# Starting memory attention inside the stage ahead of it, and loading the output weights in slices

## What was changed

In layer 0 the logits of two prompt tiles, their maxima and the first scaling move ahead of the samples' norm; the last sample tile is turned within memory attention. In layer 1 the logits of tiles 0 and 1 go in behind the first of the four page products (`fs_pv`), with maxima and one scaling between the later ones; the page rows are turned within memory attention. PE's order of turns, keys and values is new. The output weights are loaded in slices of rows instead of halves of columns, each as soon as its part of the buffer is free, and ACT rounds two slices early in layer 0 and all eight in layer 1. In the projection the first half of tile 2 goes ahead of the transposes of tile 0's norm. Lines "..." are cuts.

```diff
+            def output_slices(l, k0, k1):
+                sp.dma_start(wo_v[:, k0:k1, :], cols(w_o[l], 0, D)[:, k0:k1, :]).then_inc(S("wo_in"), 16)
+
+            def mem_keys(l, b0, b1):
+                for b in range(b0, b1):
+                    sp.dma_start(mkc[:, b], cache_mem_k[l, b].rearrange("(t p) h d -> p t (h d)", p=P)) \
+                        .then_inc(S("mk_in"), 16)
+
+            def keys_and_output_weights(l):
+
+                if l == 0:
+                    sp.wait_ge(S("rr"), 2 * ST + RH)
+                    mem_keys(0, 4, DB)
+                    output_slices(0, 0, 3)
+                    output_slices(0, 4, 6)
+                    sp.wait_ge(S("st_out"), 16 * RH)
+                    mem_keys(0, 0, 4)
+                    output_slices(0, 3, 4)
+                    output_slices(0, 6, KD)
+                else:
+                    sp.wait_ge(S("tk_cp"), 2 * NT + FH // 2)
+                    mem_keys(1, 0, 6)
+                    for q in range(3):
+                        sp.wait_ge(S("fs_pv"), q + 1)
+                        sp.wait_ge(S("wo_in"), 64 + 16 * q)
+                        output_slices(1, 3 * q, min(3 * q + 3, KD))
                     sp.wait_ge(S("fs_pv"), DB // 2)
-                else:
-                    sp.wait_ge(S("rr"), 2 * ST + RH)
-                for half in range(2):
-                    sp.dma_start(wo_v[:, :, 512 * half:512 * half + 512], cols(w_o[l], 512 * half, 512 * half + 512)) \
-                        .then_inc(S("wo_in"), 16)
+                    mem_keys(1, 6, DB)
...
-            mem_keys(0)
-            output_weights(0)
+            keys_and_output_weights(0)
...
 
-                for i in range(ST):
-                    turn(i)
-                    if i + 2 < ST:
-                        mem_logits(l, i + 2)
-                    if i == 0:
-                        pe.wait_ge(S("mk_in"), 16 * DB * (l + 1))
-                        pe.wait_ge(S("qmb"), l + 1)
-                    keys(2 * i)
-                    if i == ST - 1:
-                        sample_logits(0)
-                        sample_logits(1)
-                    values(i)
-                    keys(2 * i + 1)
+                turn(0)
+                mem_logits(l, 2)
+                values(0)
+                last_rows()
+                turn(1)
+                mem_logits(l, 3)
+                last_rows_done()
+                pe.sem_inc(S("tok_done"), 1)
+                pe.wait_ge(S("mk_in"), 16 * DB * (l + 1))
+                pe.wait_ge(S("qmb"), l + 1)
+                keys(0)
+                values(1)
+                keys(1)
+                turn(2)
+                keys(2)
+                values(2)
+                keys(3)
+                turn(3)
+                keys(4)
+                sample_logits(0)
+                keys(5)
+                sample_logits(1)
+                values(3)
+                keys(6)
                 sample_logits(2)
+                keys(7)
                 sample_logits(3)
...
                 project_tile(l, 1, (1,))
+                project_tile(l, 2, (0,))
                 cols_of(2 * l + 1, 0)
-                for i in range(2, NT):
+                project_tile(l, 2, (1,))
+                router_tile(l, 0)
+                cols_of(2 * l + 1, 1)
+                for i in range(3, NT):
...
             mem_logits(0, 0)
+            pe.wait_ge(S("rcp"), 2 * ST + RH)
+            mem_logits(0, 1)
             pe.wait_ge(S("rst"), 2 * ST + RH)
-            for i in range(NT):
-                n = ROWS[i]
-                if i == ST:
-                    pe.wait_ge(S("rcp"), 2 * ST + RH)
-                    mem_logits(0, 1)
-                    pe.wait_ge(S("head_sd"), 6)
-                else:
-                    pe.wait_ge(S("gated"), i + 1)
+            for i in range(ST):
+                pe.wait_ge(S("gated"), i + 1)
                 if i >= 2:
                     pe.wait_ge(S("tk_cp"), i - 1)
                 for h in range(RH):
-                    o = 2048 + 1024 * (i % 2) + n * h
-                    last = tr(ps[:, o:o + n], R[0:n, i, P * h:P * h + P], ident[0:n, 0:n])
+                    o = 2048 + 1024 * (i % 2) + P * h
+                    last = tr(ps[:, o:o + P], R[:, i, P * h:P * h + P], ident)
                 last.then_inc(S("tk_mm"), 1)
-            pe.wait_ge(S("tk_cp"), NT)
-            pe.sem_inc(S("tok_done"), 1)
-            mem_attention(0)
+            pe.wait_ge(S("tk_cp"), ST)
+
+            def sample_rows_turned():
+                pe.wait_ge(S("head_sd"), 6)
+                for h in range(RH):
+                    last = tr(bank(7, NS * h, NS * h + NS), R[0:NS, ST, P * h:P * h + P], ident[0:NS, 0:NS])
+                last.then_inc(S("tk_mm"), 1)
+
+            def sample_rows_copied():
+                pe.wait_ge(S("tk_cp"), NT)
+
+            mem_attention(0, sample_rows_turned, sample_rows_copied)
...
+                if q == 0:
+                    pe.wait_ge(S("fs_c"), 2)
+                    pe.wait_ge(S("fs_c2"), 2)
+                    mem_logits(1, 0)
+                    mem_logits(1, 1)
+
+            def page_rows_turned():
+                for q in range(GR):
+                    pe.wait_ge(S("fs_n"), max(q + 1, GR - 1))
+                    last = tr(bank(7, P * q, P * q + P), fres[:, q].rearrange("p r d -> p (r d)"), ident)
+                last.then_inc(S("fs_step"), 1)
+
+            def page_rows_copied():
+                pe.wait_ge(S("fs_step"), 4)
+
+            pe.wait_ge(S("fs_h"), GR)
+            mem_attention(1, page_rows_turned, page_rows_copied)
...
-                weights(0)
-                weights(1)
+                def round_some(k0, k1):
+                    if l == 0:
+                        act.wait_ge(S("wo_in"), 64)
+                        round_weights(k0, k1)
+
                 act.wait_ge(S("rs_out"), 16)
                 if l:
                     act.wait_ge(S("kv_out"), 64)
+                weights(0)
+                if l == 0:
+                    gated_columns(2)
+                    gated_columns(3)
+                weights(1)
+                if l:
+                    for q in range(3):
+                        act.wait_ge(S("wo_in"), 64 + 16 * (q + 1))
+                        round_weights(3 * q, min(3 * q + 3, KD))
                 for i in range(ST):
                     act.wait_ge(S("mp_t"), 2 * (n0 + i) + 1)
                     if n0 + i:
                         act.wait_ge(S("mp_o"), n0 + i)
                     af(mprT[:, 0:4, :], bank(4).rearrange("p (n t) -> p n t", n=4), ACT.Copy).then_inc(S("mp_c"), 1)
-                    keys(2 * i)
+                    if i == 0 and l == 0:
+                        act.wait_ge(S("head_sd"), 4)
+                        af(hrs[:, ST * RH:], hmv[:, ST * RH:, 1], ACT.Sqrt, bias=eps_hn[:, 0:1]).then_inc(S("head_sd"), 1)
+                        af(row_sq[:, 0:1], eps_ln, ACT.Exp)
+                    if i == 1:
+                        keys(0)
+                    if i == 2:
+                        keys(2)
+                    if i == 3:
+                        keys(4)
+                        round_some(0, 1)
+                        keys(5)
+                        round_some(1, 2)
                     act.wait_ge(S("mp_o"), n0 + i + 1)
                     af(MX[:, 6:8, P * i:P * i + P], bank(6, 0, 2 * P).rearrange("p (a t) -> p a t", a=2),
                        ACT.Copy).then_inc(S("mp_ev"), 1)
-                    keys(2 * i + 1)
+                    if i == 0:
+                        (page_columns if l else sample_columns)()
+                    if i == 1:
+                        keys(1)
+                    if i == 2:
+                        keys(3)
+                        act.wait_ge(S("mp_ev"), n0 + 1)
+                        mix_rounded(l, 0)
+                    if i == 3:
+                        keys(6)
+                        keys(7)
                     if i + 2 < ST:
                         weights(i + 2)
-                    if i == 2:
-                        act.wait_ge(S("mp_ev"), n0 + 1)
-                        mix_rounded(l, 0)
+
+            def gated_columns(i):
+                act.wait_ge(S("tk_mm"), i + 1)
+                o = 2048 + 1024 * (i % 2)
+                af(MX[:, 0:6, P * i:P * i + P], ps[:, o:o + 6 * P].rearrange("p (h n) -> p h n", h=6), ACT.Copy) \
+                    .then_inc(S("tk_cp"), 1)
+
+            def sample_columns():
+                act.wait_ge(S("tk_mm"), NT)
+                af(MX[:, 0:6, SEQ:TOK], bank(7, 0, 6 * NS).rearrange("p (h n) -> p h n", h=6), ACT.Copy).then_inc(S("tk_cp"), 1)
+
...
             def mem_sample(l):
-                act.wait_ge(S("wo_in"), 32 * (l + 1))
-                round_weights(0, KD)
+                if l == 0:
+                    round_weights(2, KD)
...
-            for i in range(NT):
-                n = ROWS[i]
-                if i == ST:
-                    act.wait_ge(S("head_sd"), 4)
```

(108 more changed lines are left out.)

## What the kernel has to compute

```python
def memory_attention(q, mk, mv):
    logits = jnp.einsum('blhd,bmhd->bhlm', q, mk).astype(F32) * (q.shape[-1] ** -0.5)
    p = jax.nn.softmax(logits, axis=-1).astype(mv.dtype)
    return jnp.einsum('bhlm,bmhd->blhd', p, mv)
...
    for l in range(DEPTH):
        ...  # tok: gated retention (layer 0) or forgetting attention (layer 1), mq: memory queries
        mem_out = memory_attention(mq.reshape(B, L, MEM_HEADS, MEM_HD), mem_k[l], mem_v[l]).reshape(B, L, MEM_W)
        mixed = jnp.concatenate([tok, mem_out.astype(x.dtype)], axis=-1) @ w_o[l]
        x = layer_norm(DEEPNORM_ALPHA * x + mixed, ln1_g[l], ln1_b[l])
        ffn = hierarchical_moe(x, w_group[l], b_group[l], w_route[l], b_route[l], w_up[l], w_down[l])
        x = layer_norm(DEEPNORM_ALPHA * x + ffn, ln2_g[l], ln2_b[l])
```

## Where the time went without the edit

| | |
|---|---|
| time, median of 3 runs | 1391.94 us (1388.87 to 1394.74) |
| the profiled execution's own time | 1388.74 us |
| its span in the trace | 1387.1 us |
| PE busy | 1186.0 us, 86% |
| DVE busy | 472.2 us, 34% |
| ACT busy | 377.8 us, 27% |
| chain that ended last, by engine | PE 53%, DMA 27%, DVE 12%, ACT 3%, issue 2% |

### Its profile

The page is one execution under the profiler, slowest core; times in us unless marked ns, Lnnn a source line. Parts: engine busy times, 40 slices in busy tenths (PEclk is TensorE's granted clock), DMA queues, the critical chain, the costliest instruction groups (busy, mean ns, idle before and its releaser), DMA issues.

```text
span 1387.1 us, 17592 instructions
## 1 busy us (share of the span) xinstructions
PE 1186.0 (86%) x7027; PEld 781.1 (56%) x7027; DVE 472.2 (34%) x1000; ACT 377.8 (27%) x781; POOL 115.4 (8%) x138
## 2 busy tenths in 40 slices
PE   7999998789799777788999988898899799787784
PEld 6999987567634222234879975573576443232231
DVE  3662118565710000003822119535566400000015
ACT  4122325631022111112232317621621122111114
POOL 0000013000011111100200020000000111111100
PEclk9999999899689999999999978987999699999996
DMA  8222323801899999977221406153403999999943
GB/s 326 73 81 92 106 62 108 272 16 47 335 398 424 425 425 426 425 330 271 69 92 61 160 28 216 55 175 129 119 31 152 424 419 424 425 425 426 426 181 119
DMA packets 102882, 318.99 MB, mean 230 GB/s; under 512 B 23166, under 2 KB 56078, under 8 KB 78490
## 3 DMA queue, kind: packets, MB, share of 16 engines
q1 hardware_dynamic: 89866, 287.63, 53.1%
q0 software_dynamic: 12944, 30.36, 5.7%
HBM read 302.23 MB, written 31.44 MB: 241 GB/s over the span
## 4 chain that ended last, share of the span: by engine, by line
PE 53%; DMA 27%; DVE 12%; ACT 3%; issue 2%; SPq 1%; POOLq 0%; DVEq 0%; ACTq 0%
DMA weight_ring<-in_w_up_dram 21%; PE ps L832 9%; PE ps L834 8%; PE ps L833 8%; PE ps L1092 7%; PE ps L1112 2%; DMA work<-stream_rows,ints 2%; DVE work L2559 2%; DVE small L2565 1%; DVE weight_ring_r L2169 1%; DMA weight_ring<-in_w_kv_shared_dram 1%; PE ps L996 1%; SPq L497 1%; PE ps L853 1%; PE ps L1606 1%
## 5 line engine op out<-in xcount | busy, mean ns | idle before, releaser
L2359 DVE TENSOR_TENSOR work<-ps,work 128x256 f32<-128x256 f32 x32 | 13.6, 425 | 427.2 <-ACT work L1788 427.2
L1092 PE MATMUL ps<-expert_weights,work 128*64 128x512 f32 x480 | 123.7, 634 | 33.9 <-DMA expert_weights<-in_w_up_dram 31.5
L1092 PE MATMUL ps<-weight_ring,work 128*64 128x512 f32 x512 | 117.2, 602 | 31.7 <-DMA weight_ring<-in_w_up_dram 31.7
L834 PE MATMUL ps<-mix_cols_r,weight_ring_r 128*128 128x272 f32 x352 | 103.4, 294 | 0.0
L1092 PEld LDWEIGHTS ps<-weight_ring,work 128*64 128x64 f32 x512 | 39.8, 138 | 107.8 <-issue 79.1
L1092 PEld LDWEIGHTS ps<-expert_weights,work 128*64 128x64 f32 x480 | 37.8, 145 | 108.6 <-issue 59.8
L833 PE MATMUL ps<-weight_ring_r,mix_cols_r 128*128 128x384 f32 x256 | 86.9, 339 | 0.0
L1788 ACT ACTIVATE work<-ps 128x256 f32<-128x256 f32 x32 | 12.3, 384 | 261.0 <-PE ps L1092 261.0
L1798 ACT ACTIVATE work<-ps,small 128x512 f32<-128x512 f32 x64 | 40.5, 684 | 124.6 <-PE ps L1112 121.1
L832 PE MATMUL ps<-expert_weights_r 128*128 128x512 f32 (+1 forms) x160 | 66.5, 415 | 6.3 <-DVE weight_ring_r L2169 6.1
L834 PEld LDWEIGHTS ps<-mix_cols_r,weight_ring_r 128*128 128x128 f32 x352 | 67.9, 193 | 0.0
(11 more groups left out here) (472 smaller groups left out, 2264.3 us busy)
## 6 DMA issues: line engine op xcount, KB each, us to landing
weight_ring<-in_w_up_dram SPq DMA_DIRECT2D x64, 1024.0 KB, 18.7
expert_weights<-in_w_up_dram SPq DMA_DIRECT2D x56, 1024.0 KB, 18.2
mix_cols<-in_w_down_dram SPq DMA_DIRECT2D x32, 1024.0 KB, 21.6
expert_weights<-in_w_down_dram SPq DMA_DIRECT2D x30, 1024.0 KB, 20.6
weight_ring<-in_w_in_a_dram SPq DMA_DIRECT2D x8, 1536.0 KB, 6.6
weight_ring<-in_w_o_dram SPq DMA_DIRECT2D x4, 2048.0 KB, 12.6
weight_ring<-in_w_kv_shared_dram SPq DMA_DIRECT2D x4, 1536.0 KB, 9.1
expert_weights<-expert_rows SPq DMA_DIRECT2D x6, 1024.0 KB, 9.3
```

The source lines that it names most:

```text
L834: return mm(o, a_lo, b_r, start=False, stop=(k == KD - 1))
L1092: last = mm(bank(0, rows=(t.start, t.stop)), xgT[:, k, t], up[j][:, k, :], start=(k == 0), stop=(k == KD - 1))
```

## Measured

The edit saved 1.0% of the run time.

The changed kernel takes 1375.38 us (median of 4 runs, 1371.16 to 1377.76) against 1393.24 us for the kernel before in the same runs. The ratio is 0.9896 with a 95% interval of 0.9863 to 0.9929, so 14.5 us less (9.9 to 19.1). The two medians lie 17.9 us apart, within that interval; the text reckons with the ratio. The profiled execution took 1376.35 us, its span is 1374.7 us.

What follows compares the result with a forecast made beforehand. The prediction took a serial chain through PE, DVE and ACT, not transfers, to bound the kernel where the change acts. It summed 4 + 8 + 6 = 18 us, some lost at new waits, to 1375 us, range 1365 to 1384.

Steps and rivals of the forecast that it cites:

- 4 us in layer 0: Layer 0, memory attention: transposes 2 to 3 us earlier plus about two remainders hidden, counted as 4 us in all.
- 8 in layer 1: Layer 1, page products to last weight slice: 4 to 5 us before the transposes, 5 less 1 after, 8 us.
- 6 in the projections: Projection, both layers: tile 2's first half fills PE's idle time before tile 0's transposes, 3 us a layer, 6 in all.
- the gains reached the end of the kernel: Both layers: what is gained before the projection's end should reach the end of the kernel nearly whole.
- head start of memory attention in layer 1: Layer 1, last page product to first transposes: of 9.2 us, about 4 paid back for logits, 4 to 5 gained.
- Early rounding in layer 1: Layer 1, stretch ending at 999.82: four remainders done by the last sample logits, 5 us off.
- ACT's wait: Layer 1: ACT's wait on the last weight slice takes 1 us off the 5 us from early rounding.
- earlier transposes: Layer 0, first transposes: with two maxima and exponentials ahead of the samples' norm, they come 2 to 3 us earlier.
- two slices rounded early: Layer 0, DVE's 10.0 us of remainders: two slices rounded early hide about two of the eight.
- slow matmuls: Projection: seven matmuls after tile 0's transposes take about 0.63 us each, later ones 0.39; part of 3 us a layer.
- The way to the other side: Both layers: ACT stalls tiles by what it saves, logits delay page products; 4 us lost each, about 1400 us; slower 0.03.

## Looking back

### Why the prediction came out right, term by term

The forecast was 1375 us (1365 to 1384), 18 us faster, from three terms: 4 us in layer 0, 8 in layer 1, 6 in the projections. Measured were 1375.38 us and a gain of 14.5 us (9.9 to 19.1); the traces give 2.7, 6.9 and 4.8, together 14.4. The direction and the places were right, and the gains reached the end of the kernel, as the forecast supposed. That the time agrees to 0.4 us is luck: every term came out smaller than forecast, in layer 1 two sizes were wrong and partly made up for each other, and in layer 0 one of the two reasons was wrong.

**Main cause.** The largest part of the gain is the head start of memory attention in layer 1. The first two tiles' logits run among the page products, so the first transposes follow 1.52 us behind the start of the last matmul of the page products instead of 9.65. A kernel with only this head start and the order of turns that belongs to it had a ratio of 0.9944 (0.9914 to 0.9975), 7.8 us of the 14.5 (3.5 to 12.0). In its trace the way from that matmul to the projection's product with the last of eight weight slices fell from 43.38 to 37.13 us; less the 2.00 us that the logits take among the page products, that is 4.3 us by itself, with the cost of the new order (below) in it. With early rounding beside it the head start is worth 10.1 (46.75 without and 34.68 with it, less 2.00). With the logits put back and everything else kept, the ratio was 0.9974, and layer 1 took 67.39 us from its first page product to that product with the last slice, longer than the 64.15 before the change (57.21 with all of it).

**The head start was priced too low.** The prediction took 4 to 5 us, because it charged the page products with two logits of 2.01 us each. That row is the logits of tile 2, behind the first transposes, at a granted clock of 0.50 (the 1.2 GHz level), with PE idle for 5.78 us shortly ahead of it. The two logits that were moved took 2.00 us together already before the change, right behind the page products:

```profile
956.75 2.00 PE L898 MATMUL ps<-mem_kt,mix_cols 64*128 64x256 f32 x16
```

Among the page products they took 2.00 us as well. The page products ran 1.8 us longer (22.53 against 20.77 us), so 8.13 - 1.76 = 6.4 us were gained. The Trainium skill, "TensorE: Matmul & The Clock Gate", section "What's actually happening", says that the clock is gated to one of two levels by how busy the array has lately been; the trace agrees: 0.50 in 965 to 970 us before the change, behind an idle gap of 5.78 us, 1.00 in 960 to 965 after it, behind 1.14 us.

**Early rounding in layer 1 was priced too high.** The prediction had 5 us less 1 for ACT's wait. From memory attention's first transposes to the projection's product with the last weight slice only 0.6 us were gained (33.73 to 33.16). Two things ate it. ACT rounds all eight slices and waits for the third load before it copies the first turned tile, 4.39 us after the transposes started instead of 1.29; with the third slice rounded late the kernel got 1.9 us back (33.16 to 31.29). And the new order of turns and keys, which the prediction put at nothing, costs about 1.9 us of its own (35.61 with the head start alone, against 33.73 before). Why it does was not isolated; among other things ACT's copies of the turned page rows (1.7 us), which stood ahead of the transposes, now stand between the tiles. Early rounding itself is worth 2.4 us (35.60 without it) and 4.3 with the third slice late (31.29), which is what the prediction had; four of the eight remainders on DVE then run ahead of the last sample logits.

**The parts need each other.** Early rounding without early logits makes layer 1 slower by 0.6 us (46.75 against 46.18 us over the same way, one trace each); with them it saves 2.4. The head start leaves ACT the empty time into which the rounding goes.

**Layer 0: 4 us were forecast, 2.7 came, and one of the two reasons was wrong.** The forecast had 2 to 3 us from earlier transposes, because two tiles' maxima and exponentials stand ahead of the samples' norm, and 2 from two slices rounded early. The transposes did come 2.0 us earlier (13.46 to 11.49 us behind the start of the last state product). But with the logits and maxima put back they still came 11.58 us behind it. What made room is seen in the chain of the kernel before. Ahead of the first exponentials (last line) stood the samples' gating product on DVE, the turn and the copy of the samples' rows, and a load of ACT's table:

```profile
247.23 0.96 DVE work L2513
248.23 0.57 PE ps L1352 x6
248.82 0.33 ACT mix_cols L1927
249.17 1.28 ACT L1719
250.46 1.94 ACT work L1719 x8
```

In the kernel with the logits put back none of the four is in the chain there: the change also took gating and turn behind the first transposes and lets ACT load the table earlier. The Trainium skill, "ScalarE: Activation LUTs", section "What ACT_TABLE_LOAD costs", gives about 1283 ns for a load, which the row at 249.17 shows. The early logits and maxima are worth 0.5 to 0.6 us: in two kernels with the rounding put back, both at the lower clock, the transposes came 11.49 us with them and 12.10 without, and the product with the last weight slice 46.45 and 46.94. So the forecast had the size right here by luck.

What was gained ahead of the transposes was lost behind them. From them to the product with the last weight slice passed 33.16 us before and 34.96 with all of the change but the rounding, 1.8 us more, much as in layer 1. The chain of the kernel after has the gating product there, between two tiles; that it is the reason was not tried.

```profile
263.31 0.95 DVE work L2585
```

The two slices rounded early take 2.5 us off (34.96 to 32.44), so the rounding is what layer 0 gained in the end.

**Projection: 3 us a layer were forecast, 2.9 and 1.9 came.** Tile 2's first half fills the 2.09 us in which PE waited for tile 0's norm. With the old order put back the idle time returned (2.09 and 2.08 us), and the way from the product with the last weight slice to the first expert's product grew by 1.2 and 3.4 us. Five traces with the new order and three with the old differ by 2.0 us in either layer, so the two layers are not told apart. The forecast counted slow matmuls behind the idle time too (0.63 us instead of 0.39). Before the change they stood in layer 0 alone; in layer 1 the second one behind the transposes already took 0.39:

```profile
1022.16 1.09 PE L826 MATMUL ps<-const,x_rows 128*128 128x128 f32 x8 [2.08 <-DVE x_rows L2190]
1023.33 0.39 PE L833 MATMUL ps<-weight_ring_r,expert_weights_r 128*128 128x512 f32 x1
```

**The way to the other side** was that ACT, holding rounding and table loads, stalls the tiles by as much as it saves. It happened in part: in layer 1 it took 1.9 us that the third slice's late rounding gives back. It could not turn the sign while the head start was worth 6.4.

### What to carry to other kernels

Price an instruction that is to move from its own row, and at the clock that it will meet in its new place: a tile's logits took 2.01 us where TensorE had idled and 1.00 among dense products. A size that comes out can hide a wrong reason: here the transposes came 2 us earlier with and without what was to bring them. Work that an in-order engine is given early is only free up to the time when its next consumer is ready, so order it by what it has to wait for: six slices that were there cost little, the two that were still being loaded held up the tile. And when two parts of a change seem to have separate gains, run each without the other; here one was a loss alone.

### What the runs showed of the hardware that was not expected

TensorE's clock in a stretch that no run changes differs from run to run, and is worth more than some parts of the change. The state products of layer 0 come ahead of everything that was changed on TensorE. In the kernel before they stayed at 0.71 us for eight behind an idle gap of 1.76 us; in the changed kernel with the rounding put back behind the keys, which reaches them at nearly the same time with the same gap, they took 1.24 us (timeline of PE, the kernel before, then that run; from 235 to 240 us the granted clock was 1.00 there and 0.50 here, the 1.2 GHz level):

```profile
228.65 0.71 PE L1323 MATMUL ps<-weight_ring 32*128 32x256 f32 x8
232.23 0.71 PE L1323 MATMUL ps<-weight_ring 32*128 32x256 f32 x8 [1.76 <-DVE weight_ring L2503]
...
240.46 0.71 PE L1323 MATMUL ps<-weight_ring 32*128 32x256 f32 x8 [0.24 <-DVE x_cols L2503]
```

```profile
228.76 0.71 PE L1344 MATMUL ps<-weight_ring 32*128 32x256 f32 x8
232.34 1.24 PE L1344 MATMUL ps<-weight_ring 32*128 32x256 f32 x8 [1.76 <-DVE weight_ring L2570]
...
244.93 1.24 PE L1344 MATMUL ps<-weight_ring 32*128 32x256 f32 x8
```

Of eight profiled executions the products held 0.71 us throughout in two (the kernel before and the changed one with its logits put back) and slowed to 1.24 in six. The last of them started between 240.46 and 249.66 us. The changed kernel has, with its early logits and without them, the same TensorE program up to there and falls on either side, so the changed parts alone do not decide it; what does stays open. It cost the profiled execution of the changed kernel 7.1 us (247.54 against 240.46). The stretches of layer 0 took back 5.6 of them, and at the first page product of layer 1 the two are level, 935.77 and 935.67. From the start of the last expert product to the end the eight executions took 48.4 to 52.0 us, 52.0 in the kernel before and 48.4 in the changed one, which is 3.6 us of the 12.4 between their spans. Two kernels with the same PE program from there to the first transposes, one at either clock, reached them 11.58 and 12.10 us behind the last state product, so from there on the clock costs 0.5 us. Lengths of stretches resolve parts of 2 us; single spans do not.
